# Both output products of the mixer by seven quarter products, behind the gates' products

### What does this kernel compute?

```python
y_lru = (gelu(lg) * hs) @ w_lru_o            # (T x 1024) @ (1024 x 1024)
y_ret = (silu(rg) * o) @ w_ret_o             # (T x 1024) @ (1024 x 1024)
merged = sigmoid(ga) * y_lru + sigmoid(gb) * y_ret
out = merged @ w_out
```

### What was edited?

The products of the gates no longer alternate with the output products. `gates` makes all eight gate blocks of a branch, takes their sigmoid and stores them to DRAM (`gates_lru`, `gates_ret`); the LRU branch's operand `u` is stored too (`u_rows`) and loaded back later. `mixed` then makes both output products, first that by `w_ret_o`, then that by `w_lru_o`, behind the last gate block of the retention branch.

Each operand is cut into quarters (4 of 8 blocks of the sum by 528 of 1056 tokens), each pair of output blocks of a weight into quarters too, and the pair is made by Strassen's scheme in Winograd's form: seven products of quarters in place of eight. A product of quarters is 2 column tiles of 264 x 4 blocks of the sum x 3 matmuls = 24 matmuls, so a pair takes 168. There are eight pairs. The seven parts of an operand are sums and differences of its quarters: GpSimd makes them, ScalarE writes their high part, VectorE their low part, `[128, 4 x 528]` each. VectorE makes the sums of the weights, and the weights' low parts; ScalarE their high parts. The products add up in PSUM in six banks; ScalarE copies the three states of the shared sum to SBUF, VectorE adds one of them to a bank and multiplies by the gate, loaded back from DRAM in pieces of 264 columns. Pieces of the first four pairs are stored to `merged`; those of the last four are added to it by a DMA that GpSimd issues.

The core of the diff, with the parts that are made while the last gates' products run:

```diff
-            ml = merge(nc, mixer, A, R, Jobs(M, KD), "ml", 6, "w_lru_o", None, merged_lru,
-                       (block("w_in", 4), block("w_in", 3)), ru)
-            mr = merge(nc, mixer, A, R, Jobs(M, 2 * KD + 2 * HEADS), "mr", 7, "w_ret_o", merged_lru, merged, None, rt,
-                       rt.last_turned, rt.spare_free)
+            ga = gates(nc, mixer, A, R, Jobs(M, KD), "ga", 6, gates_lru, GATES_BEFORE_HEADS,
+                       (((1, 3), block("w_in", 4)), ((1, 4), block("w_in", 3))))
+            gb = gates(nc, mixer, A, R, Jobs(M, KD + 4 + 2 * HEADS), "gb", 7, gates_ret, GATES_LAST, (), rt)
+            mx = mixed(nc, mixer, A, R, M, KD + 4 + 2 * HEADS + 4, rt, gb, u_rows, gates_lru, gates_ret, merged)
...
+    def gpsimd(pool):        # of gates
+        for j in range(2, KD - 1):
+            J.split(pool, *at[j])
+            if not following:
+                p.between(pool, j)
...
+    def vector(dve):         # of gates
+        for j in range(1, KD):
...
+            gate_input(dve, j)
+            if before:
+                p.between(dve, j)
...
+    def turned_early(pool):
+
+        heads.over(pool)
+        pool.tensor_tensor(t2, q22, q12, ALU.subtract).then_inc(turned, 1)
+        pool.wait_ge(turned, 1)
+        pool.tensor_tensor(t2, t2, q11, ALU.add).then_inc(turned, 1)
+
+    def turned_late(pool):
+
+        pool.wait_ge(part_lo_done, 2)
+        pool.wait_ge(turned, 2)
+        pool.tensor_tensor(q21, q21, t2, ALU.subtract).then_inc(turned, 1)
+        pool.tensor_tensor(q11, q12, q11, ALU.subtract).then_inc(turned, 1)
+        pool.tensor_tensor(q12, q22, q12, ALU.subtract).then_inc(turned, 1)
...
+    def during_gates(eng, j):
+
+        if eng is nc.sync:
+            if j == 4:
+                heads.over(eng)
+            if j in (4, 5):
+                eng.wait_ge(M.split_done[j - 4], turns)
+                load_w(eng, j - 4)
+        elif eng is nc.gpsimd:
+            if j == 3:
+                turned_early(eng)
+            if j == 5:
+                turned_late(eng)
+        elif eng is nc.scalar:
+            if j in (2, 3, 4):
+                part_hi_of(eng, 0, j - 2)
...
+        elif eng is nc.vector:
+            if j in (3, 4, 5):
+                part_lo_of(eng, 0, j - 3)
...
+        def product(p, bank, g, part, batch, slot, first, done):
...
+            for k in range(HK):
+                w = HK * slot + k
+                pe.matmul(out, M.w_hi[n % 2][:, w, :], part_hi[part][:, k, cols], start=(first and k == 0), stop=False,
+                          skip_group_check=True)
+                pe.matmul(out, M.w_hi[n % 2][:, w, :], part_lo[part][:, k, cols], start=False, stop=False,
+                          skip_group_check=True)
+                mm = pe.matmul(out, M.w_lo[n % 2][:, w, :], part_hi[part][:, k, cols], start=False, stop=(k == HK - 1), skip_group_check=True)
...
     def vector(dve):         # of mixed
+        last_gates.stored(dve)
+        for p in range(PAIRS):
+            which = p // SECOND
+            starts, ends = p % SECOND == 0, p == SECOND - 1
+            out(p, 0, Y, y_done, 1, y_out, ra, 1)
+            if ends:
+                part_lo_of(dve, 1, 0)
+            weights_lo(dve, p, 2)
+            if starts:
+                part_lo_of(dve, which, 4)
+            if starts:
+                part_lo_of(dve, which, 5)
+            if ends:
+                part_lo_of(dve, 1, 1)
+            weights_lo(dve, p, 3)
+            if p + 1 < PAIRS:
+                weights_sums(dve, p + 1)
+            out(p, 1, Z, z_done, 1, z_out, ra, 3)
+            if starts:
+                part_lo_of(dve, which, 6)
+            if p + 1 < PAIRS:
+                weights_lo(dve, p + 1, 0)
+            out(p, 2, Y, y_done, 2, y_out, ra, 3)
...
+            if p >= SECOND:  # of mixed, GpSimd
+                pool.wait_ge(gated, o + 1)
+                pool.dma_start(merged[b][:, cols], tile[o % RING], accum_op=ALU.add).then_inc(put[o % RING], 16)
```

More of the change, by code:

```diff
@@ L95 @@
 LOG_TERMS = 9
+HT = T // 2
+GT = HT // 2
+HK = KD // 2
 def shape_tables():
@@ L478, in lru @@
         u_done = sem("u_done")
+        u_stored = sem("u_stored")
         xp_set = sem("xp_set")
@@ L684, in vector @@
             scan(n)
[L686 to L697, removed]
     p = Programs(sync, gpsimd, tensor, scalar, vector)
-    p.u_hi_free, p.u_lo_free, p.late_k, p.after_first_gate = u_hi_free, u_lo_free, range(KD), lambda act: None
+    p.over = lambda eng: eng.wait_ge(u_done, KD)
@@ L701, in lru @@
+    p.kept = lambda eng: eng.wait_ge(u_stored, 16 * KD)
+    p.store_last = lambda act: (store_u(act, LAST - 1), store_u(act, LAST))
     p.first_block_begins, p.first_block = first_block_begins, first_block
     return p
-def merge(nc, keep, A, R, J, tag, gate_col, w_out_name, src, dst, following, before, pe_between=lambda pe, c, k: None,
-          entry=None):
+GATES_BEFORE_HEADS = ((0, 0), (1, 0), (0, 1), (1, 1), (0, 2), (1, 2), (0, 3), (0, 4))
+GATES_LAST = ((0, 0), (1, 0), (0, 1), (1, 1), (0, 2), (1, 2), (0, 3), (1, 3))
@@ L708, in merge, with gates @@
+def gates(nc, keep, A, R, J, tag, col, dst, at, following, before=None):
     M = J.M
-    with ExitStack() as ctx:
[L710 to L731, removed]
-    def sync(sp):
[L734 to L757, removed]
+    sem = lambda n: R.spend(keep.enter_context(nc.semaphore(f"{tag}_{n}")))
@@ new lines, in gates, with sync, load @@
+    psum, sg = M.psum, M.gate
+    stored = [sem(f"stored{b}") for b in range(2)]
+    sig_done = sem("sig_done")
+    w_gate = A["w_in"][0][:, col * D:(col + 1) * D]
+    def sync(sp):
+        def load(i):
+            if i < KD:
+                J.load(sp, *at[i], w_gate[:, i * P:(i + 1) * P])
+        load(2)
+        load(3)
+        for j in range(KD):
+            if j + 4 < KD - 1:
+                load(j + 4)
+            if j == 3 and following:
+                J.load(sp, *following[0][0], following[0][1])
+            if j == (4 if following else 3):
+                load(KD - 1)
+            if j == 5 and following:
+                J.load(sp, *following[1][0], following[1][1])
+            sp.wait_ge(sig_done, j * CT + CT)
+            sp.dma_start(dst[j], sg[j % 2][:]).then_inc(stored[j % 2], 16)
+            if not following:
+                p.between(sp, j)
@@ new lines, in gpsimd, with tensor @@
+    def gpsimd(pool):
+        for j in range(2, KD - 1):
+            J.split(pool, *at[j])
+            if not following:
+                p.between(pool, j)
+        if following:
+            J.split(pool, *following[0][0])
+        J.split(pool, *at[KD - 1])
+        if following:
+            J.split(pool, *following[1][0])
+        else:
+            p.between(pool, KD - 1)
+    def tensor(pe):
+        for c in range(CT):
+            J.column(pe, *at[1], c, M.xn_hi, M.xn_lo, before_k=lambda k: before.last_turned(pe, c, k) if before else None)
+        for j in range(2, KD - 1):
+            J.product(pe, *at[j], M.xn_hi, M.xn_lo)
+        if following:
+            J.product(pe, *following[0][0], M.xn_hi, M.xn_lo)
+        J.product(pe, *at[KD - 1], M.xn_hi, M.xn_lo)
@@ new lines, in scalar, with sigmoid @@
+    def scalar(act):
+        def sigmoid(j):
+            s, turn = at[j]
+            for c in range(CT):
+                J.tile_taken(act, s, turn, c)
+                cols = slice(c * CW, (c + 1) * CW)
+                act.activation(sg[j % 2][:, cols], sg[j % 2][:, cols], ACT.Sigmoid).then_inc(sig_done, 1)
+        if before:
+            before.after_first_gate(act)
+        for j in range(KD):
+            sigmoid(j)
+            if before:
+                p.between(act, j)
+            elif j == 1:
+                p.store_last(act)
@@ new lines, in gate_input @@
+    def gate_input(dve, j):
+        s, turn = at[j]
+        if j >= 2:
+            dve.wait_ge(stored[j % 2], 16 * (j // 2))
+        for c in range(CT):
+            cols = slice(c * CW, (c + 1) * CW)
+            J.tile_ready(dve, s, turn, c)
+            dve.tensor_tensor(sg[j % 2][:, cols], psum[s][c][:, 0:CW], M.r[:, cols], ALU.mult).then_inc(M.tile_free[s], 1)
+    def vector(dve):
+        if following:
+            gate_input(dve, 0)
+        for j in range(1, KD):
+            if j == KD - 1 and following:
+                p.first_values(dve)
+            gate_input(dve, j)
+            if before:
+                p.between(dve, j)
@@ L773, in tensor @@
-    def tensor(pe):
[L774 to L789, removed]
@@ L791, in scalar @@
-    def scalar(act):
[L792 to L820, removed]
@@ L822, in vector @@
-    def vector(dve):
[L823 to L844, removed]
+            for i in range(8):
+                o = 8 * p + i
+                if i == 4 and p + 2 < PAIRS:
+                    load_w(sp, p + 2)
+                if o + RING < 8 * PAIRS:
+                    load_sg(o + RING)
+                if p < SECOND:
+                    sp.wait_ge(gated, o + 1)
```

(175 more changed lines are left out.)

234 lines of the change are left out of this document (184 added, 50 removed).

### Where does the old version spend its time?

The page is one execution under the profiler, slowest core; times in us unless marked ns, Lnnn a source line. Parts: engine busy times, 40 slices in busy tenths (PEclk is TensorE's granted clock), DMA queues, the critical chain, the costliest instruction groups (busy, mean ns, idle before and its releaser), DMA issues. The chain is left out here.

```text
span 1831.3 us, 25733 instructions
## 1 busy us (share of the span) xinstructions
PE 1771.6 (97%) x10069; PEld 1545.6 (84%) x10069; DVE 1124.6 (61%) x1453; ACT 809.0 (44%) x900; POOL 307.9 (17%) x190
## 2 busy tenths in 40 slices
PE   8999999999999999999999979989999999999993
PEld 7999989999999999999999968847777777777772
DVE  8777661113566555554732243457888888899886
ACT  6456550001222222232300022227878887787875
POOL 0000022221000000000133310022332322343231
PEclk8999999999999999999999989989999999999997
DMA  4111112223111111111122456558999999999994
GB/s 158 32 47 52 52 35 70 70 71 117 49 38 34 37 37 49 37 34 37 50 94 94 166 175 225 199 207 326 369 388 378 384 381 378 383 386 394 383 341 153
DMA packets 146659, 316.54 MB, mean 173 GB/s; under 512 B 11170, under 2 KB 106626, under 8 KB 121865
## 3 DMA queue, kind: packets, MB, share of 16 engines
q1 hardware_dynamic: 136040, 287.81, 42.5%
q0 software_dynamic: 10528, 27.48, 5.5%
HBM read 288.18 MB, written 36.47 MB: 177 GB/s over the span
## 5 line engine op out<-in xcount | busy, mean ns | idle before, releaser
L243 PE MATMUL job_ps<-xn_hi,w_hi 128*128 128x352 f32 x1488 | 495.4, 333 | 2.0 <-issue 2.0
L245 PE MATMUL job_ps<-xn_hi,w_lo 128*128 128x352 f32 x1488 | 479.1, 322 | 0.0
L244 PE MATMUL job_ps<-xn_lo,w_hi 128*128 128x352 f32 x1488 | 478.3, 321 | 0.0
L243 PEld LDWEIGHTS job_ps<-xn_hi,w_hi 128*128 128x128 f32 x1488 | 280.4, 188 | 5.8 <-issue 2.7
L244 PEld LDWEIGHTS job_ps<-xn_lo,w_hi 128*128 128x128 f32 x1488 | 281.1, 189 | 2.5 <-issue 0.3
L245 PEld LDWEIGHTS job_ps<-xn_hi,w_lo 128*128 128x128 f32 x1488 | 280.0, 188 | 0.0
L2485 DVE TENSOR_TENSOR ex_raw_lo<-ex_raw,ex_w_hi 128x2048 fp32r<-128x2048 f32 x88 | 200.0, 2284 | 11.2 <-ACT ex_w_hi L2350 11.1
L212 POOL CAST w_hi<-w_raw 128x1024 fp32r<-128x1024 f32 x30 | 34.3, 1143 | 942.1 <-PE job_ps L245 721.9
L2350 ACT ACTIVATE ex_w_hi<-ex_raw 128x2048 fp32r<-128x2048 f32 x88 | 168.7, 1917 | 52.0 <-PE ex_y L2219 23.9
L797 ACT ACTIVATE gate<-gate 128x352 f32<-128x352 f32 x48 | 22.5, 497 | 258.8 <-DVE gate L820 258.8
L2485 DVE TENSOR_TENSOR u_lo<-u,ex_w_hi 128x2048 fp32r<-128x2048 f32 x52 | 118.3, 2286 | 13.8 <-ACT ex_w_hi L2350 11.7
(11 more groups left out here) (333 smaller groups left out, 3405.3 us busy)
## 6 DMA issues: line engine op xcount, KB each, us to landing
ex_raw<-in_w_chunks SPq DMA_DIRECT2D x88, 1024.0 KB, 9.9
u<-in_w_chunks SPq DMA_DIRECT2D x52, 1024.0 KB, 8.8
raw_more<-in_w_chunks SPq DMA_DIRECT2D x52, 1024.0 KB, 9.1
w_raw<-in_w_in SPq DMA_DIRECT2D x64, 512.0 KB, 4.1
merged_lru<-gate SPq DMA_DIRECT2D x8, 528.0 KB, 4.6
spare<-merged_lru SPq DMA_DIRECT2D x8, 528.0 KB, 5.3
merged<-gate SPq DMA_DIRECT2D x8, 528.0 KB, 4.7
w_raw<-in_w_lru_o SPq DMA_DIRECT2D x8, 512.0 KB, 3.7
```

The lines of the kernel that those rows point to most:

```text
L243: pe.matmul(out, M.w_hi[s][:, k, :], x_hi[:, k, cols], start=(k == 0), stop=False)
L244: pe.matmul(out, M.w_hi[s][:, k, :], x_lo[:, k, cols], start=False, stop=False)
L245: mm = pe.matmul(out, M.w_lo[s][:, k, :], x_hi[:, k, cols], start=False, stop=(k == KD - 1))
```

### What were the times without the change?

| | before |
|---|---|
| median of 3 runs | 1831.26 us (1830.99 to 1831.44) |
| the profiled execution | span 1831.3 us |
| PE busy | 1771.6 us, 97% |
| PEld busy | 1545.6 us, 84% |
| DVE busy | 1124.6 us, 61% |
| ACT busy | 809.0 us, 44% |
| POOL busy | 307.9 us, 17% |
| DVE, product tile times gate, 128x352 (line 837), 48 times | 524 ns each |
| POOL, cast of a weight block 128x1024 (line 212) | 1143 ns each |

### Did it help?

Run time went up by 1.1%.

| | before | after |
|---|---|---|
| median | 1831.35 us (4 runs, 1830.99 to 1831.47) | 1851.82 us (4 runs, 1850.89 to 1852.66) |
| ratio | | 1.0111, 95% interval 1.0097 to 1.0125 |
| profiled execution, span | 1831.3 us | 1849.1 us |
| first matmul of the projection | 1083.11 us | 1100.68 us |

The kernel is slower by 20 us. The profiled execution shows 17.8 of them, and 17.6 are there when the projection begins: the loss is made wholly in the mixer.

What follows compares the result with a forecast made beforehand. The prediction took TensorE to bound the kernel where the change acts. It summed 1831.3 - 23 + 11 (wait in the last gates with the clock) + 5 + 8 + 1.5 to about 1834 us, range 1821 to 1844.

Steps and rivals of the forecast that it cites:

- The saving: In the eight pairs of output blocks, 264-column matmuls at an estimated 0.119 us each save TensorE about 23 us.
- The wait for GpSimd in the last gates: Before gate block 6, GpSimd makes three quarter differences ahead of splitting the weights, so TensorE idles for about 10 us.
- the clock after it: After the idle stretch in the last gates, TensorE loses another 1 to 1.5 us, as at the handover.
- The first pair: At the pairs' start, VectorE waits for gates loaded back, then subtracts three more parts at 2.4 us each: about 5 us.
- Around the fourth and fifth pair: Around these pairs, seven more subtractions and GpSimd's traffic together cost about 8 us.
- The tail through GpSimd's adding store: At the tail, GpSimd's adding store costs 1 to 2 us more than the plain store.

### Why the prediction missed

The prediction was 1834 us, range 1821 to 1844; measured were 1851.8 us. It named the places of the loss, and one term of its sum, the pairs around the fourth, was less than half of what it came to.

The main cause of the measured slowdown is GpSimd's differences of quarters (the sums and differences of an operand's quarters that Strassen's scheme multiplies), in two places. In the last gates they stand ahead of a weight split: TensorE waits 11.1 us for it and runs at half the clock for 18 matmuls after; with these differences moved behind the splits alone the kernel took 1840.16 us in place of 1851.82. In the fourth of the eight pairs they hold VectorE's subtractions up: TensorE waits 12.0 us, and the pair takes 35.1 us in place of 20.45; with those differences cut to one column, so that the work is left out, the kernel took 1837.33 us. With both it took 1826.56 us, 0.9971 of the kernel before (0.9958 to 0.9983). So the saving is real, and these two places, which cost 25 us together, take more than all of it.

Step by step, from the two traces:

| term | predicted | measured |
|---|---|---|
| matmuls: 1152 of 352 columns out, 1344 of 264 in | -23 | 163.6 - 183.2 = -19.6 |
| wait in the last gates (start to start), with the clock | +11 | 11.3 + 2.4 = +13.7 |
| first pair above 20.45 us | +5 | +4.2 |
| third, fourth and fifth pair above 20.45 us | +8 | 1.7 + 14.7 + 4.5 = +20.9 |
| handover to the projection | +1.5 | 12.85 - 10.94 = +1.9 |

These add up to +21.1; the profiled executions differ by 17.8, as the new one reached the end of the heads 3 us sooner than eight products fewer explain. The start of the first pair also varies by up to 2.7 us from one execution to the next: it lay at 899.2 us in the changed kernel and at 901.9 us in the one with the fourth pair's differences cut, which is the same up to there.

- **The saving, 23 us.** It came to 19.6. It was sized by 0.45 ns a column, read from matmuls of 352 and 512 columns as if they had no fixed cost. The 264-column ones take 0.1218 us, not 0.119: from 352 to 264 the slope is 0.424 ns a column (0.1591 less 0.1218 over 88), which leaves an estimated 10 ns for each matmul, if the rest is a straight line. 1344 matmuls in place of 1152 pay it more often. The 512-column matmuls (0.232 us) stood in another stage, with 96 columns of weights, and lie 5 ns above that line. The Trainium skill, TensorE: Matmul & The Clock Gate, section "Wait — 56ns, not 53.3ns?", gives a fixed cost of about 2.5 ns for back-to-back matmuls at the full clock; the trace agrees that there is a fixed cost and shows one some four times as large here, where each matmul has its own weight load.
- **The wait for GpSimd in the last gates, about 10 us, and the clock after it, 1 to 1.5.** Right: 11.1 us; the clock cost 2.4. The order of the steps was as foretold, down to VectorE's low part some 3 us into the next gate block (GpSimd starts at 854.2, block 4's last matmul column is evicted at 851.3).
- **The first pair, 5 us.** Right in size: 4.2 us, most of it one wait of 2.5 us and half the clock after it. Of its two reasons one is seen: the wait ends with VectorE's last part subtraction (at 919.2 us). Gates that have to be loaded back held VectorE nowhere in this pair. And VectorE's work in an undisturbed pair was 11.1 us (the second), not about 14. That the sum came near is in part luck.
- **Around the fourth and fifth pair, "seven more subtractions and GpSimd's traffic cost about 8 us".** This is the step that failed. Third to fifth pair lost 20.9 us. The prediction gave one figure for VectorE's subtractions and GpSimd's traffic together, without working either out. With GpSimd's differences cut to one column these pairs still lost 7 us: that much is VectorE's own, and 8 would have been near it. The other 14 are GpSimd's traffic, which was all but left out. The traces show how it costs: beside GpSimd's differences a VectorE instruction with two inputs in SBUF waits until the GpSimd instruction under way is done, and its own length does not matter: 0.69 us became 5.13 beside instructions of 5.0 us, 2.43 beside 2.36, and 1.80 beside an estimated 1.2 (a quarter of 4.76). Those with an input in PSUM kept their 0.42 us. Subtractions whose result nobody needed, put beside VectorE's in place of the cut differences, held it up as well, and the fourth pair took 28.6 us in place of 20.45; so it is the traffic. With the true differences in instructions of a half or a quarter of the length TensorE's largest wait fell from 12.0 to 4.6 us though GpSimd finished later, so it is not the dependence. The Trainium skill, SBUF — State Buffer, section "Who interferes with whom", has this as a rule: "A DVE instruction with two SBUF inputs contends with a GpSimd instruction that reads SBUF", an exclusive lock held for the whole instruction. By that rule, the trace agrees in which instructions are held and which are spared, and in size for those above. In one place the hold was longer: with the late differences moved behind the splits, one VectorE subtraction of 2.35 us lasted 11.61, through two GpSimd instructions of 4.8 us. The rows of before held a hint: VectorE's 1056-element subtraction took 1.245 us at the median and 2.325 at the most, and the longest was the one that began beside GpSimd's split of a weight block.
- **The tail through GpSimd's adding store, 1 to 2 us.** Right: 1.9 us. The projection's first load was issued 5.1 us after VectorE's last gated piece, where it had been 3.1.

What stays open: what the changed kernel would take with GpSimd's differences spread over pairs in which VectorE has room, and why one VectorE subtraction sat out two GpSimd instructions in a row where the others got their turn after one. Cutting the instructions shorter where they stand is not enough: with both the late differences moved and the instructions shortened the kernel took 1839.42 us, hardly less than the 1840.16 us of the move alone, because most of the toll moved from the fourth pair into the fifth (35.4 and 25.0 us became 26.4 and 31.2).

### What carries over to other kernels?

Work given to GpSimd because "it is idle" is paid by VectorE too, wherever both work on SBUF: price it as at least one whole GpSimd instruction for each VectorE instruction with two SBUF inputs that meets it, and place it where VectorE's next result is not awaited. In an engine's queue look at what stands behind the inserted work: 16 us of differences, two of which nobody needed for another 30 us, stood ahead of a 3.4 us split that was needed at once, and moving them behind it gave 11.7 us back. And price a matmul from two widths of the same kind of matmul, with its fixed part, before counting on a scheme that makes more and narrower ones.

### What was not expected of the hardware?

- Beside each other VectorE and GpSimd mostly alternate by instructions and hold each other: VectorE's 0.69 us became 5.13 (and in one place 2.35 became 11.61, through two of GpSimd's), and GpSimd's four instructions of 528 elements took 8.65 us in place of the 5.07 of one of 2112. Shorter instructions lower the longest single wait and raise the sum: GpSimd's differences in the fourth pair took 18 us in long instructions and 24 us in short ones.
- One instruction of GpSimd on few elements can be held in the same way: with its differences cut to one column, the third one (4 elements a partition) took 2.42 us, beside a VectorE subtraction of 2.36 us that had started at the same time.
